# A routed expert stage in float32: jobs of 64 slots in two passes, and weights laid out in 8 KB rows

### What is the reference?

```python
D_MODEL = 1024; SEQ = 256; D_FF = 2816; N_EXPERTS = 8; TOP_K = 2
def swiglu(h, w_gate, w_up, w_down):
    return (jax.nn.silu(h @ w_gate) * (h @ w_up)) @ w_down
def moe_swiglu(h, router_w, router_b, w_gate, w_up, w_down):
    logits = (h @ router_w + router_b).astype(jnp.float32)
    top_vals, top_idx = lax.top_k(logits, TOP_K)
    probs = jax.nn.softmax(top_vals, axis=-1)
    gates = jnp.sum(jax.nn.one_hot(top_idx, N_EXPERTS, dtype=probs.dtype) * probs[..., None], axis=-2)
    out = jnp.zeros(h.shape, jnp.float32)
    for e in range(N_EXPERTS):
        out = out + gates[..., e:e + 1] * swiglu(h, w_gate[e], w_up[e], w_down[e])
```

### What does the change do?

The weights are laid out anew by the host, as copies without arithmetic: each unit is one block of 1 MB with a row of 8 KB for each partition. The other loads of weights use the same layout.

The experts are put into pairs of a big job of 128 slots and a small one of 64. The table counts, for each expert, whether it has more than 64 tokens (a big job), at most 64 (a small job), or a rest above 128 (another job); expert 0 always has a big one. The number of pairs is the larger of four and the number of big jobs, five or six from 9 and 11 jobs on. Small jobs that find no room take a big one's place. `rest` is the number of pairs less one; the last pair is written out behind the loop without a successor.

A small job's high and low halves stand side by side in one stationary operand `jobs` (64 + 64 columns), so a product with `wh` and one with `wl` give all four combinations, the rows of the high half in partitions 0 to 63 and those of the low half in 64 to 127. The copy `both` goes through four full-precision products with `fold` (two identity blocks), which add the two halves and transpose in one; silu and product are then taken on the transposed 64 columns (`gateT`, `actT`).

Gate and up run two iterations ahead of down, each iteration with a bank of its own. A whole pair (22 steps) is one loop body. In the routing, h itself is transposed back into `xn` and gathered, which drops the modulation of each job; the softmax and the gates move behind the first pick and the table; the broadcast of the gate moves behind the first gather.

The diff, cut to the expert stage, the routing's order on TensorE and ScalarE and the layout:

```diff
@@ -56,7 +56,10 @@
 NJ = FF // PANEL
 KK = UNIT // D
 SEG = 6
-JOBS = 14
+ITERS = 2 * NJ
+UNITS = 3 * ITERS
+JOBS = 16
+HALF = P // 2
 SMALL = 104
...
+        def unit_a(s):
+
+            return moe0 + 3 * s + 4
+
+        def unit_b(s):
+            return moe0 + 3 * s + 5
+
+        def unit_d(s, last):
+
+            return moe0 + 3 * s + 6 - (2 * (s - ITERS + 3) if last and s >= ITERS - 2 else 0)
+
+        def is_big(it):
+            return it % ITERS < NJ
+
+        def seen(it, m):
+
+            return NJ * m + it // ITERS * NJ + it % NJ + 1
...
+            def load_moe(n, m, e, which, j):
+
+                sp.wait_ge(split_done, START + n - RING + 1 + UNITS * m)
+                sp.dma_start(raw[:, slot(n)], moe_unit(e, which, j)).then_inc(landed[slot(n)], 16)
+
+            for n in range(4):
+                load_moe(moe0 + n, 0, 0, n % 2, n // 2)
...
+            def load_two(m, last):
+                e = [expert_of(2 * m), expert_of(2 * m + 1)]
+                if not last:
+                    e.append(expert_of(2 * m + 2))
+                for s in range(ITERS):
+                    if not last or s + 2 < ITERS:
+                        it = s + 2
+                        load_moe(unit_a(s), m, e[it // NJ], 0, it % NJ)
+                        load_moe(unit_b(s), m, e[it // NJ], 1, it % NJ)
+                    load_moe(unit_d(s, last), m, e[s // NJ], 2, s % NJ)
+
+            with sp.Fori(0, rest) as m:
+                load_two(m, False)
...
@@ -476,7 +509,7 @@
                 if n == dense0 + 2:
                     act.wait_ge(hTl_done, 8)
                 elif n == moe0 + 2:
-                    act.wait_ge(lg_ps, 1)
+                    act.wait_ge(hn_ps, 4)
                 act.activation(pair_of(n)[0], raw[:, slot(n)], ACT.Copy).then_inc(hi_done, 1)
 
             def root_mean(n):
@@ -635,58 +668,94 @@
                     turned_product(NJ - 1, NT)
                     gb_evac(1)
 
+            hi(moe0 + 2)
+            for q in range(4):
+                t, half = divmod(q, 2)
+                act.wait_ge(hn_ps, q + 1)
+                act.activation(xn[:, t, half * 512:half * 512 + 512], B[4 + q][:], ACT.Copy).then_inc(hn_done, 1)
+
...
+            def hi_moe(n, m):
+                act.wait_ge(landed[slot(n)], 16 * ((START + n) // RING + 1) + 16 * (UNITS // RING) * m)
+                act.wait_ge(gemm_done, n - 2 + UNITS * m)
+                act.activation(pair_of(n)[0], raw[:, slot(n)], ACT.Copy).then_inc(hi_done, 1)
+
+            def first_step(it, m, done):
+
+                act.wait_ge(gemm_done, done)
+                if is_big(it):
+                    if not (isinstance(m, int) and it == 0):
+                        act.wait_ge(big_act, seen(it, m) - 1)
+                    act.activation(mgate[:], B[it % 2][:, 0:PANEL], ACT.Silu).then_inc(big_sg, 1)
+                else:
+                    act.activation(both[:], B[it % 2][:], ACT.Copy).then_inc(small_copy, 1)
+
+            def second_step(it, m):
+
+                if is_big(it):
+                    act.wait_ge(big_tp, seen(it, m))
+                    act.activation(mth[:, it % 2].rearrange("p k t -> p (k t)"), B[2][:, 0:KK * P], ACT.Copy).then_inc(big_th, 1)
+                else:
+                    act.wait_ge(small_tp, seen(it, m))
+                    act.activation(gateT[:].rearrange("p k t -> p (k t)"), B[2][:, 0:P], ACT.Silu).then_inc(small_sg, 1)
+
+            def small_high(it, m):
+                act.wait_ge(small_act, seen(it, m))
+                act.activation(mth[:, it % 2, :, 0:HALF], actT[:, it % 2], ACT.Copy).then_inc(small_th, 1)
+
+            def two_jobs(m, last):
+                for s in range(ITERS):
+                    follows = not last or s + 1 < ITERS
+                    if follows:
+                        first_step(s + 1, m, (unit_b(s - 1) if s else moe0 + 3) + 1 + UNITS * m)
+                    if not last or s + 2 < ITERS:
+                        hi_moe(unit_b(s), m)
+                    if not is_big(s):
+                        small_high(s, m)
+                    if s == 0:
+                        job_out(2 * m - 1, moe0 + 4 + UNITS * m)
+                    if s == NJ:
+                        job_out(2 * m, unit_d(NJ - 1, last) + 1 + UNITS * m)
+                    hi_moe(unit_d(s, last), m)
+                    if not last or s + 3 < ITERS:
+                        hi_moe(unit_a(s + 1), m)
+                    if follows:
+                        second_step(s + 1, m)
+                    if s == 4:
+                        job_in(2 * m + 1, False)
+                    if s == 15 and not last:
+                        job_in(2 * m + 2, True)
+
...
@@ -986,14 +1055,17 @@
                     deep(dense0 + 3 * NJ - 1, 0, actTh, actTl, 0, NT, False, True)
 
 
-            pe.wait_ge(hT_done, 16)
             pe.wait_ge(r_landed, 32)
+            for k in range(KD):
+                pe.wait_ge(hT_done, 12 + k // 2 + 1)
+                for t in range(NT):
+                    ins = pe.matmul(B[2 + t][:, 0:EXPERTS], hT[:, k, t * P:t * P + P], rw[:, k], start=(k == 0), stop=(k == KD - 1), skip_group_check=True)
+            ins.then_inc(lg_ps, 1)
             for t in range(NT):
-                for k in range(KD):
-                    ins = pe.matmul(B[2][:, t * EXPERTS:(t + 1) * EXPERTS], hT[:, k, t * P:t * P + P], rw[:, k], start=(k == 0), stop=(k == KD - 1), skip_group_check=True)
-            ins.then_inc(lg_ps, 1)
-            broadcast_gate(3)
-            keep_busy(4, 18)
+                for half in range(2):
+                    for k in range(4):
+                        ins = pe.transpose(B[4 + 2 * t + half][:, k * P:k * P + P], hT[:, 4 * half + k, t * P:t * P + P], ident[:])
...
+            def gate_or_up(n, m, it, part):
+
+                pe.wait_ge(split_done, START + n + 1 + UNITS * m)
+                h, l = whl(n, KD)
+                ps = B[it % 2][:, part * PANEL:(part + 1) * PANEL]
+                for k in range(KD):
+                    if is_big(it):
+                        ins = three(ps, k, k == KD - 1, jobh[:, k], jobl[:, k], h[:, k], l[:, k])
+                    else:
+                        pe.matmul(ps, jobs[:, k], h[:, k], start=(k == 0), stop=False, skip_group_check=True)
+                        ins = pe.matmul(ps, jobs[:, k], l[:, k], start=False, stop=(k == KD - 1), skip_group_check=True)
+                ins.then_inc(gemm_done, 1)
+
+            def turn_step(it, m):
+
+                first = isinstance(m, int) and it == 0
+                if is_big(it):
+                    pe.wait_ge(big_act, seen(it, m))
+                    if it % NJ:
+                        pe.wait_ge(big_tl, seen(it, m) - 1)
+                    elif not first:
+                        pe.wait_ge(small_act, seen(it, m) - 1)
+                    for kk in range(KK):
+                        ins = pe.transpose(B[2][:, kk * P:kk * P + P], mact[:, kk * P:kk * P + P], ident[:])
+                    ins.then_inc(big_tp, 1)
+                else:
+                    pe.wait_ge(small_copy, seen(it, m))
+                    if it % NJ:
+                        pe.wait_ge(small_act, seen(it, m) - 1)
+                    else:
+                        pe.wait_ge(big_tl, seen(NJ - 1, m))
+                    for q in range(2 * KK):
+                        ins = pe.matmul(B[2][:, q * HALF:q * HALF + HALF], both[:, q * P:q * P + P], fold[:], start=True, stop=True, skip_group_check=True)
+                    ins.then_inc(small_tp, 1)
...
+            def two_jobs(m, last):
+                for s in range(ITERS):
+                    it = s + 2
+                    more = not last or it < ITERS
+                    if more:
+                        if it % NJ == 0:
+                            pe.wait_ge(jobl_done, 2 * m + 1 + it // NJ)
+                        pe.wait_ge(big_act if is_big(s) else small_copy, seen(s, m))
+                        gate_or_up(unit_a(s), m, it, 0)
+                    if not last or s + 1 < ITERS:
+                        turn_step(s + 1, m)
+                    if s == 4:
+                        gather(2 * m + 1, False)
+                    if s == 15 and not last:
+                        gather(2 * m + 2, True)
+                    if more:
+                        gate_or_up(unit_b(s), m, it, 1)
+                    if s in (1, 2):
+                        scatter(2 * m - 1, False, s - 1)
+                    if s in (12, 13):
+                        scatter(2 * m, True, s - 12)
+                    down(unit_d(s, last), m, s)
+
+            gather(0, True)
+            broadcast_gate(3)
             clear_acc(1)
+            keep_busy(4, 4)
+            pe.wait_ge(gb_done, 4)
+            pe.wait_ge(jobl_done, 1)
+            gate_or_up(moe0, 0, 0, 0)
+            gate_or_up(moe0 + 1, 0, 0, 1)
...
-            with pe.Fori(0, pairs) as m:
-                for b in range(2):
```

(64 more changed lines are left out.)

495 lines of the change are left out of this document (253 added, 242 removed).

### What does the profiler show before the change?

The page is one execution under the profiler, slowest core; times in us unless marked ns, Lnnn a source line. Parts: engine busy times, 40 slices in busy tenths (PEclk is TensorE's granted clock), DMA queues, the critical chain, the costliest instruction groups (busy, mean ns, idle before and its releaser), DMA issues.

```text
span 1606.4 us, 27288 instructions
## 1 busy us (share of the span) xinstructions
PE 1516.7 (94%) x10540; PEld 1388.2 (86%) x10540; DVE 1271.5 (79%) x1309; ACT 978.7 (61%) x974; POOL 66.9 (4%) x55
## 2 busy tenths in 40 slices
PE   2998999999999989998999999999999999999996
PEld 2997966999987988775899999999999999999995
DVE  6797687776666886756888888888888888888886
ACT  2576653433334766542677777777777777777774
POOL 0003200000000033100000000000000000000000
PEclk8999999999999999998999999999999999999998
DMA  9768327588866664150899999999999999999994
GB/s 328 245 207 274 121 77 249 193 286 295 294 239 199 223 220 147 53 171 7 281 350 365 314 355 318 356 357 314 355 337 336 364 304 349 344 337 351 319 351 161
DMA packets 303635, 431.55 MB, mean 269 GB/s; under 512 B 11560, under 2 KB 261728, under 8 KB 302560
## 3 DMA queue, kind: packets, MB, share of 16 engines
q1 hardware_dynamic: 303584, 430.85, 78.8%
HBM read 429.77 MB, written 1.05 MB: 268 GB/s over the span
## 4 chain that ended last, share of the span: by engine, by line
PE 72%; DVE 11%; ACT 6%; issue 6%; DMA 3%; SPq 1%; POOL 0%; DVEq 0%; ACTq 0%
PE bank L697 21%; PE bank L698 21%; PE bank L699 21%; DVE wl L1069 3%; ACT wh L480 3%; PE bank L1013 2%; DMA adaw<-in_ada_w 2%; ACT h L647 2%; PE bank L957 2%; DVE acc L1081 2%; DMA raw<-in_ada_w 1%; PE bank L766 1%; DVE hT L1106 1%; SPq L279 1%; DVE diag L1134 1%
## 5 line engine op out<-in xcount | busy, mean ns | idle before, releaser
L1069 DVE TENSOR_TENSOR wl<-raw,wh 128x2048 fp32r<-128x2048 f32 x355 | 813.5, 2294 | 202.2 <-ACT wh L480 190.8
L480 ACT ACTIVATE wh<-raw 128x2048 fp32r<-128x2048 f32 x355 | 679.0, 1916 | 234.3 <-PE bank L699 158.2
L697 PE MATMUL bank<-wh,jobh 128*128 128x256 f32 x1424 | 409.1, 287 | 2.6 <-DVE wl L1069 1.8
L699 PE MATMUL bank<-wh,jobl 128*128 128x256 f32 x1424 | 401.0, 282 | 0.0
L698 PE MATMUL bank<-wl,jobh 128*128 128x256 f32 x1424 | 400.9, 282 | 0.0
L697 PEld LDWEIGHTS bank<-wh,jobh 128*128 128x128 f32 x1424 | 269.4, 189 | 9.7 <-DVE wl L1069 5.9
L698 PEld LDWEIGHTS bank<-wl,jobh 128*128 128x128 f32 x1424 | 269.7, 189 | 3.1
L699 PEld LDWEIGHTS bank<-wh,jobl 128*128 128x128 f32 x1424 | 272.0, 191 | 0.0
L697 PE MATMUL bank<-wh,hTh 128*128 128x256 f32 x608 | 175.1, 288 | 2.0 <-DVE hTl L1100 2.0
L697 PE MATMUL bank<-wh,actTh 128*128 128x512 f32 x440 | 172.5, 392 | 0.4 <-DVE actTl L1372 0.4
L698 PE MATMUL bank<-wl,actTh 128*128 128x512 f32 x440 | 172.3, 392 | 0.0
(11 more groups left out here) (254 smaller groups left out, 1960.5 us busy)
## 6 DMA issues: line engine op xcount, KB each, us to landing
raw<-in_moe_w_gate SPq DMA_DIRECT2D x90, 1024.0 KB, 6.8
raw<-in_moe_w_up SPq DMA_DIRECT2D x90, 1024.0 KB, 7.5
raw<-in_moe_w_down SPq DMA_DIRECT2D x89, 1024.0 KB, 7.0
raw<-in_w_in SPq DMA_DIRECT2D x40, 1024.0 KB, 9.7
adaw<-in_ada_w SPq DMA_DIRECT2D x80, 512.0 KB, 4.7
raw<-in_w_out SPq DMA_DIRECT2D x16, 1024.0 KB, 5.0
raw<-in_dense_w_gate SPq DMA_DIRECT2D x11, 1024.0 KB, 7.7
raw<-in_dense_w_up SPq DMA_DIRECT2D x11, 1024.0 KB, 10.1
```

Of the source, the lines that this page charges most:

```text
L480: act.activation(pair_of(n)[0], raw[:, slot(n)], ACT.Copy).then_inc(hi_done, 1)
L697: pe.matmul(ps, ah, bh, start=(k == 0), stop=False, skip_group_check=True)
L699: return pe.matmul(ps, al, bh, start=False, stop=last, skip_group_check=True)
L1069: dve.tensor_tensor(l, raw[:, slot(n)], h.bitcast(F32), ALU.subtract).then_inc(split_done, 1)
```

### How long did it take before?

| | |
|---|---|
| median of 3 executions | 1613.7 us (1612.25 to 1616.18) |
| the profiled execution | 1607.96 us, span 1606.4 us |
| mean granted TensorE clock | 0.979 |
| busy, share of the span | TensorE 94%, its weight loads 86%, VectorE 79%, ScalarE 61%, GpSimd 4% |
| moved by DMA | 431.55 MB, 269 GB/s over the span |
| chain that ended last | TensorE 72%, VectorE 11%, ScalarE 6% |

### What happened to the run time?

Run time went down by 4.7%.

| | before | changed |
|---|---|---|
| median | 1613.8 us (4 runs, 1612.3 to 1616.2) | 1538.5 us (4 runs, 1537.0 to 1538.9) |
| profiled execution | 1608.0 us | 1538.9 us |
| its span | 1606.4 us | 1537.1 us |

The ratio is 0.953 with a 95% interval of 0.9514 to 0.9547: faster, by 75.4 us. The forecast was 1551 us, a gain of 63, and the range 1532 to 1590 holds the result.

What follows compares the result with a forecast made beforehand. TensorE was taken to bound the kernel before, VectorE the small steps after. -55.1 - 9.3 + 6 + 2.5 - 6.5 = -62.4 on the profiled 1608.0 gives 1545.6; plus 5.7 for the median, 1551 us, range 1532 to 1590.

Steps and rivals of the forecast that it cites:

- Term A: Two-pass steps of the small jobs take 7.5 us for 8.66 (bounds 7.1 and 8.66), in four pairs: -55.1 us.
- B: Last pair written out without a successor: the ninth job's gate and up (5.7) and gather (3.6) leave, -9.3 us.
- C: Changes of job: a pair pays 14.7 us for 13.2, jump back of 1.0 included; +6 us over four pairs.
- Term D: Start of the expert stage: TensorE waits 4.6 us around VectorE's first subtractions, for 2.1 before; +2.5 us.
- Term E: Routing ahead of the experts: first expert product near 758 us instead of 764.66; -6.5 us (bounds -3 and -9).
- Term F: Gate and up weight rows grow from 1 KB to 8 KB: worth nothing by itself, cover for Term A.
- rival 1: Weight loads set the small steps: 373 GB/s where 419 are needed, 11 us more, 1562 us; chance 0.10.
- Rivals 2 to 4: In small steps: hand-overs between engines, 1586 us, chance 0.15; TensorE's clock at 1.2 GHz, 1709, 0.03; split not acting, 0.04.
- Rival 4: The split does not act: a fifth pair runs (+190 us) or small steps stay at 8.66, 1602 us; chance 0.04.

### Why the prediction came out as it did

**Bound.** Right: TensorE before, VectorE in the plain small steps after. One product fewer brought nothing, half of the subtractions 27 us.

**Term A, two passes.** The direction and the bound were right, the size of the small step was not. I took 7.5 between VectorE's 7.1 and the old step, because four paths lay close together; the plain step is 7.0 to 7.4, mean 7.2. The failed step is that allowance for hand-overs: with 3.9 us of VectorE work the same order of instructions ran at 6.46, within a hundredth of TensorE's sum. The last two steps of a pair came out as forecast: TensorE's gate units begin at 943.32 and 951.75, and the last product (0.23 us) begins at 959.18, so they are 8.4 and 7.7 us long for the 8.3 and 7.7. (`mgate` shows 8.9 and 9.6, but the second is a matter of where it stands: at the start of a pair it waits for the last `down` as well, and the next step is shorter by it, 7.6 to 7.7 without a jump.)

**Terms A, B and C together.** A pair was to take 203.8 - 14.1 + 1.5 = 191.2 and took 188.8, 190.2 and 190.2; the last was to take 203.8 - 12.8 + 1.5 - 9.3 = 183.2 and took 176.9. That is 10.7 us under the forecast. In a pair behind a jump (856.51 to 1046.68, from the small job's first gate unit to that of the next pair) the 11 small steps with their extras took 86.8 for the forecast 90.5, the big ones about what was said, and gap and slow products gave part of it back. No ninth gate and up was run; C, the extras of a change of job, shows in the steps of 8.3, 8.9 and 11.2 us at scatters and gather, where I had them. The jump back, for which C had 1.0 from no row, cost 1.8 at each of the two jumps.

**Term D, start.** From the first product (757.94) to the first `yh` (772.96) are 15.0 us, and the forecast's terms left 10.3 (823.0 - 55.9 for the stage, less 756.8 for the pairs). Most of these 4.7 us are work moved, not added: gate and up of the second iteration now stand ahead of the loop, and the last pair is shorter by them. I had counted only stalls there. Pairs and start together are 6.0 under the forecast.

**Term E, routing.** -6.5 forecast, -6.7 measured, but as a difference of two numbers: the routing itself became some 9.7 us shorter (my bound was -9), and this execution came to it 3.0 late. Nothing shows a cause for the 3.0: among the experiments that leave everything up to the first product alone, the first `mgate` lies anywhere from 761.9 to 765.4, and the layout alone left the kernel before as it was. Undoing the order costs 4.8, so at most half of the 9.7 has been traced to a cause; the early logits, the missing modulation and the postponed softmax were not taken out one by one.

**Term F, rows, and rival 1.** Right that the layout is cover for A and nothing by itself (ratio 0.9999 alone). The cover is worth 20 us, nearly twice the 11 of rival 1. With short rows the loads reach 367 GB/s and not 373, against a demand of 434 rather than 419; by rival 1's own sum, 11 steps would take 94.3 us for 90.3, 16 us in four jobs. The trace has 14 in the small jobs' steps and 6 behind the jumps. The 429 that the new rows reached in the best window (1320 to 1330 us) are near the 434 taken from before's first loads. The Trainium skill's 358 (DMA: Bandwidth & Descriptors, Bandwidth) was passed before (373) and after (429). The 425 for a core alone that the Trainium skill also gives (HBM Reference, Specifications) is near what was measured.

**Rivals 2 to 4.** Hand-overs showed only as the 0.2 us for which VectorE stands in every other plain step; the clock was 1.00 in the windows of the small steps (it fell to 0.83 at the jumps); four pairs ran. (Rival 4's 1602 is the forecast with small steps of 8.66, and keeps C and D; B and E alone would have given 1598.)

**The sum.** On the profiled execution: 1545.6 forecast, 1538.9 measured, 6.7 too high, of which 6.0 are pairs and start. On the median: 12.5 too high. The other 6 are the 5.7 that I added because before's profiled execution lay under its median. The changed kernel's is 0.5 above its own, so the offset did not carry over; it looks like a chance of one execution.

### What carries over to other kernels?

Price each engine's work per step on its own; where several engines come out close, the step was the largest of the sums in both cases measured here (VectorE's 7.1 and TensorE's 6.45) and needed no allowance for their closeness beyond 0.1 to 0.2 us. When work is taken from the busiest engine, count what the new form adds to it and where the next two bounds lie: here 2.8 us a step were taken from TensorE, 0.6 were added by the new form, VectorE's bound stood 0.7 above what was left, and the DMA queue, freed by longer rows, lay just below. An edit that measures nothing in the old kernel can be what the new one stands on.

### What did the runs show of the hardware?

- At a jump back over the long body of the loop TensorE stood for 2.85 us with no wait that the profile shows, and its next products took 0.21 us instead of 0.12 (granted clock 0.83 over the 10 us from 960); with the pairs written out both are gone, 1.8 us for each of two pairs.
- A single core's loads reached 419 to 429 GB/s over rows of 8 KB, and 367 (60 us) to 373 (10 us) over a mix of two thirds 1 KB and one third 4 KB rows, with the queue full in both (shares 1.01 and 1.02, 1.08 and 1.06).
- A GpSimd operation of 0.46 us takes 2.2 beside a VectorE subtraction of two SBUF operands, and lengthens VectorE's by 0.28.
- A granted clock of 0.83 through a small job with half of TensorE's products cost nothing, as VectorE was the bound.
